# A ring of split weights placed 64 bytes higher in SBUF, in a two-block transformer kernel

## Chip, cores and metric

The kernel runs on one core of a Trainium2 chip, as one launch. The metric is the device time in microseconds; the program before is given by the median of three runs.

## The reference, cut to what matters

The input is one sequence of 512 tokens with 1024 features. It goes through two layers of a first model and one layer of a second, all in float32:

- layer 1: RMS norm with a modulation from `c`, a gated MLP with chunked causal spatial mixing (2 x 2048 wide), then a SwiGLU with 2816 hidden columns;
- keys and values shared by the layer behind, then layer 2: attention with forget gates over 16 heads, and another SwiGLU of the same size;
- the second model's layer: a chunked recurrent cell (4 heads), sparse attention over the 128 best keys chosen by an indexer (8 heads), an output product over 12 x 128 rows, a gate with a second input, and a last RMS norm.

What the change touches is common to all of it: each dense product `activation @ weight`, some two dozen weight matrices between 128 x 1024 and 1024 x 5632, read from HBM once.

## The kernel before

**Products in three parts.** Each dense product is done at fp32r speed but near float32 accuracy. Weight and activation are each split into a rounded part and the rest, and three matmuls are added up in PSUM: high by high, high by low, low by high (`products`, L1635, issues them at L1638, the line on which the profile books them). So each product has one operand out of the weight ring and one out of an activation tile.

**The weight ring.** `raw` (L149), four slots of 128 partitions x 4 x 256 floats (4 KB per partition each), takes the weights as they come from HBM. `w_hi` (L151) has the same shape. `w_lo` (L150) lies at the address of `raw` and is written over it in place. One *unit* fills one slot: `load_unit` (L392) waits on SP until PE has used the slot's last tenant (`w_used`) and issues the DMA at L396; `split_hi` (L854) on ScalarE copies `raw` to `w_hi` with rounding (L859); `split_lo` (L861) on GpSimd writes `w_lo = raw - w_hi` (L866); PE waits on `w_split`. There are 296 units, in 22 stages.

**Three layouts of a product.** Feature-major stages (`gemm`, L1641) hold the weight still in the array (LDWEIGHTS from the ring) and stream 512 tokens of the activation: 24 matmuls of 512 columns for a unit. Token-major stages hold the activation still and stream 256 columns out of the ring: 48 matmuls for a unit. The four output stages (`gemm_out`, L1738) use the slots as 2 x 512 floats and stream 512 columns out of the ring: 24 matmuls for a unit. In a few places a group is done in two halves of 256 tokens. Counted over the stages, 1,760 triples of matmuls have 512 columns and a ring operand, and 1,184 triples have 256: 8,832 matmuls.

**Addresses.** `place` (L137) hands out byte addresses within the partition, rising from 16512 (L134), in steps of 32, or takes one given by hand. `raw` and `w_lo` are at 16512, `w_hi` at 32896, `x_tok` at 49280, the split activations `hh` and `hl` at 65664 and 82048; every tile that is large or that PE reads stands at a multiple of 128 (L181 rounds up before the scratch tiles), and 128 bytes above a multiple of 256, except `gain_row` and what shares its place, which are at a multiple of 256. Within a tile PE reads pieces of 512 bytes or a multiple, so they keep that. One tile has pieces that do not: `mv` (L255), whose heads are 257 floats wide, so that the 16 pieces of one block row start 0 to 60 bytes above a multiple of 128 (L2090 reads them on PE, L1342 writes them on ScalarE). `xpad` (L271) is written by ScalarE from 12 bytes above such a multiple (L1330), and VectorE reads it at 4, 8 and 12 bytes above (L2587). The phase area behind everything begins at 127616 and must have 99 KB of room (L204 and the assertion under it); it has 99.34.

**Order of the work.** PE goes through the stages in a fixed order. ScalarE and GpSimd split one to two units ahead of PE. SP refills a slot as soon as PE is done with it, so three units (of 24 or 48 matmuls) lie between the refill and PE's return to the slot. The weights' modulation vectors are summed on VectorE beside the first stages.

Of the kernel before, what the change touches and what calls it, by code (L numbers as in the profile page):

```python
# [126 lines left out]
def build_program(nc, io):  # L127
    S = number_stages()
    ctx = ExitStack()
    with ctx:  # L130
# [4 lines left out]
        cursor = [base]  # L135

        def place(name, shape, dt=F32, at=None):  # L137

            size = int(np.prod(shape[1:])) * 4
            if at is None:  # L140
                at = cursor[0]
                cursor[0] += (size + 31) // 32 * 32
            return nc.alloc_sbuf_tensor_at(name, shape, dt, offset=at)

        K = 1024
        turn_d = nc.dram_tensor("turn_d", (5, 32, P), F32, kind="Internal").ap()

        ring_at = cursor[0]
        raw = place("raw", [P, RING, KU, COLS])  # L149
        w_lo = place("w_lo", [P, RING, KU, COLS], F32R, at=ring_at)  # L150
        w_hi = place("w_hi", [P, RING, KU, COLS], F32R)  # L151
        x_tok = place("x_tok", [P, NB, D])
        h_at = cursor[0]
        hh = place("hh", [P, DC, T], F32R)
# [2628 lines left out]
```

## Time and profile before

| | |
|---|---|
| three runs | 1916.91, 1917.83, 1919.65 us; median 1917.83 |
| the profiled execution | 1915.63 us |
| its span | 1913.9 us |
| granted TensorE clock, mean | 0.996 of full speed |
| PE busy | 1870.6 us (98%) |
| weight loads (PEld) busy, beside PE | 1578.0 us |
| GpSimd, VectorE, ScalarE busy | 957.2, 789.8, 731.7 us |
| DMA | 239.93 MB, mean 125 GB/s |

Span and device time differ by what lies around the first and last instruction (1.7 us here). PE's busy time is the time in which at least one matmul was in flight; since matmuls overlap, a matmul's own duration is longer than the distance from its start to the next one's. That distance is what each costs in a dense stretch. It is read from the start column of the timeline, or as count and total in a row that merges equal matmuls.

### The profile page before, as it was taken

How to read it: one execution, taken by the hardware profiler on the slowest of the kernel's cores; microseconds unless marked ns; L12 is line 12 of the kernel's file. 1: busy time of each engine (PE TensorE's matmuls, PEld its weight loads, DVE VectorE, ACT ScalarE, POOL GpSimd, SP SyncE). 2: the span in 40 equal slices, each digit the busy share in tenths (PEclk: the TensorE clock that was granted, in tenths of full speed). 3: DMA queues.
4: the chain of work that ended last, by engine and by line, in shares of the span. 5: the costliest groups of instructions: out<-in, count | busy, mean ns of one | idle time of the engine just before them, and what ended most of it. 6: DMA issues, size and time to landing. Idle time of an engine off the chain costs nothing. (4 is left out here: it accounts for less than half of the span.)

```text
span 1913.9 us, 26927 instructions
## 1 busy us (share of the span) xinstructions
PE 1870.6 (98%) x10342; PEld 1578.0 (82%) x10342; DVE 789.8 (41%) x1390; ACT 731.7 (38%) x1201; POOL 957.2 (50%) x552
## 2 busy tenths in 40 slices
PE   7999999999999999999999999999999999999998
PEld 4997888888888878978578888888886988876998
DVE  5676543544334235545744101000137871227223
ACT  4324324422221245455846222222254332458235
POOL 2535653555554445475533555554353444557652
PEclk9999999999999999999999999999999999999999
DMA  9554543565656422335522333333232334321232
GB/s 344 197 182 162 167 156 107 176 188 185 197 180 209 154 88 79 96 91 141 157 69 78 99 98 91 95 99 111 78 96 68 94 100 106 90 81 40 71 104 92
DMA packets 224057, 239.93 MB, mean 125 GB/s; under 512 B 15988, under 2 KB 183708, under 8 KB 223564
## 3 DMA queue, kind: packets, MB, share of 16 engines
q1 hardware_dynamic: 219124, 222.54, 37.9%
q10 hardware_dynamic: 4824, 15.88, 2.5%
q8 instruction: 75, 1.23, 0.3%
q14 instruction: 34, 0.28, 0.0%
HBM read 235.51 MB, written 2.87 MB: 125 GB/s over the span
## 5 line engine op out<-in xcount | busy, mean ns | idle before, releaser
L866 POOL TENSOR_TENSOR w_lo<-raw,w_hi 128x1024 fp32r<-128x1024 f32 (+1 forms) x296 | 719.3, 2444 | 489.1 <-ACT w_hi L859 473.8
L1638 PE MATMUL acc<-hh,w_hi 128*128 128x512 f32 (+1 forms) x1472 | 553.1, 376 | 7.8 <-POOL w_lo L866 3.6
L1638 PE MATMUL acc<-hh,w_lo 128*128 128x512 f32 (+1 forms) x1472 | 546.9, 372 | 0.0
L1638 PE MATMUL acc<-hl,w_hi 128*128 128x512 f32 (+1 forms) x1472 | 546.8, 371 | 0.0
L859 ACT ACTIVATE w_hi<-raw 128x1024 fp32r<-128x1024 f32 (+1 forms) x292 | 303.9, 1052 | 396.9 <-DMA raw<-in_ffn_w_down 153.7
L1638 PEld LDWEIGHTS acc<-hh,w_hi 128*128 128x128 f32 x1472 | 277.8, 189 | 66.1 <-issue 16.5
L1638 PEld LDWEIGHTS acc<-hh,w_lo 128*128 128x128 f32 x1472 | 277.8, 189 | 48.0
L1638 PEld LDWEIGHTS acc<-hl,w_hi 128*128 128x128 f32 x1472 | 278.1, 189 | 45.8
L2199 DVE SCALAR_TENSOR_TENSOR ada_wide<-ada_raw,c_act,ada_wide 128x1024 f32<-128x1024 f32 x84 | 157.3, 1872 | 148.1 <-DMA ada_raw<-in_ada_w 118.3
L1638 PE MATMUL acc<-w_hi,hh 128*128 128x256 f32 x672 | 190.9, 284 | 0.0
L1638 PE MATMUL acc<-w_hi,hl 128*128 128x256 f32 x672 | 190.4, 283 | 0.0
L1638 PE MATMUL acc<-w_lo,hh 128*128 128x256 f32 x672 | 190.4, 283 | 0.0
L1554 POOL TENSOR_TENSOR act_lo<-tmp,act_hi 128x512 f32 (+1 forms) x44 | 56.7, 1289 | 218.5 <-DVE act_hi L2490 218.5
L1638 PEld LDWEIGHTS acc<-w_hi,hh 128*128 128x128 f32 x672 | 129.1, 192 | 0.4 <-issue 0.2
L1638 PEld LDWEIGHTS acc<-w_lo,hh 128*128 128x128 f32 x672 | 129.1, 192 | 0.2
L1638 PEld LDWEIGHTS acc<-w_hi,hl 128*128 128x128 f32 x672 | 129.0, 192 | 0.0
L1219 ACT ACTIVATE tmp<-acc 128x512 f32<-128x512 f32 x44 | 26.3, 598 | 250.9 <-PE acc L1638 250.9
L2488 DVE TENSOR_TENSOR tmp<-acc,tmp 128x512 f32<-128x512 f32 x44 | 30.4, 691 | 222.4 <-ACT tmp L1219 222.2
L2509 DVE RECIPROCAL tmp<-tmp 128x512 f32<-128x512 f32 x16 | 53.5, 3346 | 52.6 <-ACT tmp L1243 52.6
L1638 PE MATMUL acc<-w_hi,act_hi 128*128 128x512 f32 x176 | 69.0, 392 | 0.0
L1638 PE MATMUL acc<-w_hi,act_lo 128*128 128x512 f32 x176 | 68.6, 390 | 0.0
L1638 PE MATMUL acc<-w_lo,act_hi 128*128 128x512 f32 x176 | 68.5, 389 | 0.0
(551 smaller groups left out, 2798.5 us busy)
## 6 DMA issues: line engine op xcount, KB each, us to landing
raw<-in_ffn_w_gu SPq DMA_DIRECT2D x176, 256.0 KB, 3.2
raw<-in_w_in SPq DMA_DIRECT2D x52, 512.0 KB, 3.6
ada_raw<-in_ada_w SPq DMA_DIRECT2D x50, 512.0 KB, 6.2
raw<-in_ffn_w_down SPq DMA_DIRECT2D x44, 512.0 KB, 3.7
raw<-in_a_w_in SPq DMA_DIRECT2D x32, 512.0 KB, 3.8
ada_raw<-in_ada_w ACTq DMA_DIRECT2D x30, 512.0 KB, 4.8
raw<-in_a_w_out SPq DMA_DIRECT2D x16, 512.0 KB, 3.7
ada_raw<-in_kv_ada_w SPq DMA_DIRECT2D x16, 512.0 KB, 5.4
```

The source lines that it names most:

```text
L859: act.activation(w_hi[:, s, part, :], raw[:, s, part, :], ACT.Copy).then_inc(w_split_hi, 1)
L866: eng.tensor_tensor(w_lo[:, s, part, :], raw[:, s, part, :], w_hi[:, s, part, :].bitcast(F32), ALU.subtract).then_inc(w_split, 1)
L1219: act.activation(tmp[:, j, :], sums(j)[:, 0, :], ACT.Silu).then_inc(sg_ready, 1)
L1554: pool.tensor_tensor(act_lo[:, ds(f, 1), :], tmp[:, 2 + j:3 + j, :], act_hi[:, ds(f, 1), :].bitcast(F32), ALU.subtract).then_inc(act_ready, 1)
L1638: ins = pe.matmul(out, w, x, start=first and n == 0, stop=last and n == len(pairs) - 1, skip_group_check=check)
L2199: dve.scalar_tensor_tensor(ada_wide[:], ada_raw[:, n % 2, :], c_act[:, k:k + 1], ada_wide[:], ALU.mult, ALU.add) \
L2488: dve.tensor_tensor(tmp[:, 2 + j, :], sums(j)[:, 1, :], tmp[:, j, :], ALU.mult).then_inc(acc_read["dve"], 1)
L2509: dve.reciprocal(tmp[:, c % 2, :], tmp[:, c % 2, :])
```

## The change

The first free address is moved up by 64 bytes before the ring is placed, and by another 192 behind the ring. `raw` and `w_lo` go from 16512 to 16576 and `w_hi` from 32896 to 32960: both now start 64 bytes above a multiple of 128. `x_tok` and everything behind it that takes its address from the cursor go up by 256 (`x_tok` to 49536, `hh` to 65920, the phase area to 127872), so these stand to 128 and to 256 as before; the room of the phase area becomes 99.09 KB.

```diff
@@ build_program
         turn_d = nc.dram_tensor("turn_d", (5, 32, P), F32, kind="Internal").ap()
 
+        cursor[0] += 64
         ring_at = cursor[0]
         raw = place("raw", [P, RING, KU, COLS])
         w_lo = place("w_lo", [P, RING, KU, COLS], F32R, at=ring_at)
         w_hi = place("w_hi", [P, RING, KU, COLS], F32R)
+        cursor[0] += 192
         x_tok = place("x_tok", [P, NB, D])
```

No instruction is added, removed or moved; only addresses differ.

## Rows read from the trace of the kernel before

**Rows 1.** The page's first part: busy time, share of the span, instructions.

```profile
PE 1870.6 (98%) x10342; PEld 1578.0 (82%) x10342; DVE 789.8 (41%) x1390; ACT 731.7 (38%) x1201; POOL 957.2 (50%) x552
```

**Rows 2.** Waits of PE, longest first: line waited for, total us, times, longest.

```profile
PE aux L1873 <- POOLq L1494: 5.9, 1, 5.9
...
PE acc L1638 <- POOL w_lo L866: 3.6, 4, 1.4
...
PE aux L1638 <- POOL w_lo L866: 1.7, 4, 0.5
```

**Rows 3.** PE groups by form: count, busy us, mean ns, idle before.

```profile
L1638 PE MATMUL acc<-hh,w_hi 128*128 128x512 f32 x1216 | 479.4, 394 | 2.2 <-issue 1.5 <-POOL hl L1500 0.7
...
L1638 PE MATMUL acc<-w_hi,hh 128*128 128x256 f32 x672 | 190.9, 284 | 0.0
...
L1638 PE MATMUL aux<-sq_hi,head_ones_r 128*128 128x512 f32 x16 | 6.2, 390 | 0.0
```

**Rows 4.** Timeline of PE, ten distances of a feature-major stage: start, us each.

```profile
1149.66 0.39 PE L1638 MATMUL acc<-hh,w_hi 128*128 128x512 f32 x1
...
1151.93 0.39 PE L1638 MATMUL acc<-hl,w_hi 128*128 128x512 f32 x1
```

**Rows 5.** Timeline of PE, ten distances of a token-major stage.

```profile
1499.82 0.28 PE L1638 MATMUL acc<-w_hi,hl 128*128 128x256 f32 x1
...
1501.02 0.28 PE L1638 MATMUL acc<-w_hi,hh 128*128 128x256 f32 x1
```

**Rows 6.** Timeline of PE, merged float32 matmuls that stream `mv` and `ws_t`'s partner.

```profile
1712.66 1.46 PE L2090 MATMUL ada_ps<-mv,m_s 128*128 128x257 f32 x6
...
249.79 1.05 PE L1920 MATMUL aux<-ws_t,v 128*128 128x128 f32 x8
```

**Rows 7.** Lines L2090, L1920, L2587, L1342, L1330: duration min/median/max in ns.

```profile
L2090 PE MATMUL ada_ps<-mv,m_s x24: 380/380/381, 1712.7 to 1731.8; 128*128 128x257 f32 x24
...
L1920 PE MATMUL aux<-ws_t,v x128: 269/275/276, 156.4 to 254.2; 128*128 128x128 f32 x128
...
L2587 DVE SCALAR_TENSOR_TENSOR tmp<-xpad,par_c,tmp x24: 750/752/2734, 1439.2 to 1491.0; 128x512 f32<-128x512 f32 x24
...
L1342 ACT ACTIVATE mv<-acc x4: 1026/1028/1030, 1494.4 to 1528.9; 128x1024 f32<-128x1024 f32 x4
...
L1330 ACT ACTIVATE xpad<-acc x4: 1022/1024/1026, 1437.5 to 1483.2; 128x1024 f32<-128x1024 f32 x4
```

**Rows 8.** Lines L859 and L866, the two splits: duration min/median/max in ns.

```profile
L859 ACT ACTIVATE w_hi<-raw x292: 615/1059/1112, 33.5 to 1893.1; 128x1024 fp32r<-128x1024 f32 x144, 128x512 fp32r<-128x512 f32 x2
...
L866 POOL TENSOR_TENSOR w_lo<-raw,w_hi x296: 1292/2398/3439, 34.6 to 1893.8; 128x1024 fp32r<-128x1024 f32 x146, 128x512 fp32r<-128x512 f32 x2
```

**Rows 9.** Timelines of SP, ACT and POOL in a feature-major stage (gu1).

```profile
1123.49 0.93 SPq L396 DMA_DIRECT2D raw<-in_ffn_w_gu  x2
...
1128.91 0.93 SPq L396 DMA_DIRECT2D raw<-in_ffn_w_gu  x2
...
1129.36 1.05 ACT L859 ACTIVATE w_hi<-raw 128x1024 fp32r<-128x1024 f32 x1
1132.75 1.06 ACT L859 ACTIVATE w_hi<-raw 128x1024 fp32r<-128x1024 f32 x1 [2.34 <-DMA raw<-in_ffn_w_gu]
...
1132.24 4.75 POOL L866 TENSOR_TENSOR w_lo<-raw,w_hi 128x1024 fp32r<-128x1024 f32 x2
```

**Rows 10.** Timelines of SP, ACT, POOL and PE in an output stage (fox_out).

```profile
1001.04 0.37 SPq L396 DMA_DIRECT2D raw<-in_b_w_o  x1
...
1004.66 1.06 ACT L859 ACTIVATE w_hi<-raw 128x1024 fp32r<-128x1024 f32 x1 [0.56 <-DMA raw<-in_b_w_o]
...
1005.80 2.39 POOL L866 TENSOR_TENSOR w_lo<-raw,w_hi 128x1024 fp32r<-128x1024 f32 x1 [3.11 <-ACT w_hi L859]
...
1008.24 0.50 PE L1638 MATMUL aux<-w_hi,og_hi 128*128 128x512 f32 x1 [0.43 <-POOL w_lo L866]
```

**Rows 11.** DMA issues into the ring: count, KB each, median us to landing.

```profile
raw<-in_ffn_w_gu SPq DMA_DIRECT2D x176, 256.0 KB, 3.2
raw<-in_w_in SPq DMA_DIRECT2D x52, 512.0 KB, 3.6
```

**Rows 12.** The page's costliest groups, weight loads: count, busy us, mean ns, idle before.

```profile
L1638 PEld LDWEIGHTS acc<-hh,w_hi 128*128 128x128 f32 x1472 | 277.8, 189 | 66.1 <-issue 16.5
...
L1638 PEld LDWEIGHTS acc<-w_hi,hh 128*128 128x128 f32 x672 | 129.1, 192 | 0.4 <-issue 0.2
```

## Prediction

> **What bounds the kernel now.** Four views, in this order. The page's first part: PE is busy for 1870.6 of 1913.9 us, so only 43.3 us are without a matmul in flight; no other engine is above 50% [rows 1]. The waits of PE say what those gaps wait for: of the ring's work, GpSimd's `w_lo` stands there with 3.6 and 1.7 us over 8 waits, and nothing else of it [rows 2]. The groups by form say what fills the rest: the products of L1638 with one operand out of the ring [rows 3]. The timeline, last, says what one of them costs. In a feature-major stage ten distances take 1151.93 - 1149.66 = 2.27 us, so 227 ns for 512 columns [rows 4]; in a token-major one 1501.02 - 1499.82 = 1.20 us, 120 ns for 256 [rows 5]. The reader is to see that the 394 and 284 ns of the groups are latencies, the 227 and 120 ns the price. Count times price: 5,280 x 227 + 3,552 x 120 ns = 1199 + 426 = 1625 us, 85% of the span. Whatever an address does to this distance is multiplied by 8,832; whatever it does elsewhere must first reach PE.
>
> **The two distances split.** 227 - 120 = 107 ns for 256 columns is 0.42 ns each, the 2.4 GHz level. What is left is fixed: 227 - 213.3 = 13.7 and 120 - 106.7 = 13.3 ns; I use 13.3. It does not depend on the operand's length, nor, by the same durations in both groups of 512 columns, on which tile it is: `sq_hi`, 384 bytes above a multiple of 512, has 390 ns like the others [rows 3].
>
> **The change, part by part.** Instructions, waits and queues: none added, removed or moved. So all of it is the price of an address.
>
> 1. *256 bytes more for everything behind the ring.* These tiles keep their place to 128 and to 256. Nearest row: `sq_hi`, which already stands at 384 to 512 where `hh` stood at 128 and now stands at 384, runs at the same 390 ns [rows 3]. Cost 0 on PE; on the vector engines there is nothing that tells the two places apart, 0 from both sides.
>
> 2. *PE reads a ring operand 64 bytes above a multiple of 128.* No ring read of the kernel before does that. The nearest rows are plain float32: `mv` is streamed from starts 0 to 60 bytes above such a multiple. Six of them merged take 1.46 us, less the last one's 0.38 that is (1.46 - 0.38) / 5 = 216 ns for 257 columns; `v`, on the multiple, has (1.05 - 0.275) / 7 = 111 ns for 128 [rows 6, 7]. At two columns' time each (2 x 257 / 2.4 = 214.2, 2 x 128 / 2.4 = 106.7) the fixed parts are 1.8 and 4.0 ns: off the grid it is no larger, and the 24 durations are 379 to 381 ns whatever the start [rows 7]. So I take 0. The ends: upward, the fixed part is paid twice, +13.3 ns x 8,832 = +117 us; downward, all that it has over float32's 1.8 ns goes, -11.5 x 8,832 = -102 us. No row excludes either, since neither the fp32r form nor a start of exactly 64 is among the rows. I take 0 since the only off-grid reads in the trace are free.
>
> 3. *ScalarE's split, `raw` to `w_hi`.* 1059 ns for 1024 elements on the grid; off it, ScalarE writes `mv` in 1028 and `xpad` in 1024 ns, both out of PSUM [rows 7, 8]. 0, with 0 to +0.05 us a unit as bounds from its own spread up to 1112 ns.
>
> 4. *GpSimd's split.* Median 2398 ns, largest 3439 [rows 8]; no off-grid GpSimd row exists. VectorE's nearest, `xpad` read at 4, 8 and 12 bytes off, has a minimum of 750 and a median of 752 ns, so the three starts are alike and its maximum is not a matter of start [rows 7]. I take 0; bounds 0 and +1.0 us a unit (every one as slow as the slowest).
>
> 5. *The DMA into `raw`.* 3.2 us to landing for a half unit of 512-byte rows, 3.6 for a unit of 1024-byte rows [rows 11]. All its destinations stand at 128 to 256 now and at 192 after. I take 0; as bounds nothing below and, above, the landing's own growth by a tenth, 0.3 us, and for the range a whole microsecond.
>
> **What hides 3 to 5, and where it doesn't.** In gu1 PE frees a slot every 1128.91 - 1123.49 = 5.42 us. The refill issued at 1123.49 is split by ScalarE at 1129.36 and by GpSimd in the first half of the pair that begins at 1132.24, done at 1134.6; PE is back at that slot 3 units after the issue, at 1139.7. Cover: 5.1 us; for the refill of 1128.91, done at 1137.0 and due at 1145.2, it is 8.2 [rows 9]. GpSimd's load there is 2 x 2.4 us of splits and one 1.3 us chunk in 10.9 us, so even +1.0 a split fits. No cover is left in the tails of the output stages: in fox_out the refill issued at 1001.04 is in ScalarE's hands at 1004.66, in GpSimd's from 1005.80 to 1008.19, and PE, which waited 0.43 us, starts at 1008.24 [rows 10]. Eight such waits are in the trace [rows 2]. So the bounds of 3 to 5 cost 8 x (0.05 + 1.0 + 0.3) = 10.8 us at most, or 8 x 0.3 = 2.4 us for the landing alone.
>
> **Sum.** 0 + 0 + 0 + 0 + 0 on the profiled execution's 1915.6 us. That execution is 2.2 us under the median of the three runs, which themselves lie 2.7 us apart (0.14%); against the median the forecast is 1917.8 us. About 0.2%, 3.8 us, is what a measurement of this kernel can tell from no change.
>
> **One rule that speaks against the change.** The rows show the landing at one place of the destination only, 128 above a multiple of 256, with 3.2 and 3.6 us [rows 11]; they say nothing on 192. The Trainium skill, "DMA: Bandwidth & Descriptors", section "How a descriptor splits into AXI transactions", says that a transaction starts at a 256-byte boundary and that bytes ahead of the start still cost beats. By that rule a 512-byte row goes from 20 to 22 beats and a 1024-byte row from 36 to 38, an estimate of 10% and 6% more; that is the fourth case below, and it alone would leave the sum within 0.2%.
>
> **The rivals.**
>
> *B, faster: the fixed part is a collision.* Each ring product overlaps a weight load with a stream (weight loads are busy 1578.0 us beside PE [rows 1]), and before the change both operands start at the same place to 128. If that is what the 13.3 ns are, moving one operand by half of 128 frees it. For: float32 products, with their 1.8 to 4.0 ns, show that no fixed part of this size is needed [rows 6]. Against: the distances are 227 and 120 ns wherever in the slot they read, and float32's `v` and `ws_t` also start at the same place to 128, and pay 4.0. Full price -102 us: 1816. It decides from 3.8 us / 8,832 = 0.43 ns a matmul; with one tenth of the full price, 1908. The Trainium skill's "TensorE: Matmul & The Clock Gate", section "Wait — 56ns, not 53.3ns?", gives 2.5 ns as the fixed part; an estimate by it would be 10.8 x 8,832 = 95 us less, 1822. The rows' 13.3 ns disagree with it as things stand.
>
> *C, slower: a ring read that starts at 64 costs an access more.* If PE fetches in pieces of 128 bytes, each read of 512, 1024 or 2048 bytes now touches one piece more. Place: all 8,832 products, through the weight load in feature-major stages, through the stream in the others. Point of decision again 0.43 ns a matmul. For: nothing off the grid by a whole 64 bytes has been seen in fp32r. Against: `mv`'s reads of 1028 bytes cross into a further piece from every start and pay nothing [rows 6, 7], and in feature-major stages the weight load of 189 ns [rows 12] has 227 ns to hide in. Full price +117 us: 2035; with one tenth, 1930.
>
> *D, slower: the supply.* Landing or splits grow as in the bounds and are felt only at the 8 bare waits: +2.4 to +10.8 us, 1920 to 1929.
>
> *Nothing new at all* (the operands' places to 64 and below are unchanged, so a chip that cares only for those sees no change) gives the forecast's own time and is part of it.
>
> **How the numbers follow.** Forecast 0.62; B 0.16, C 0.17, D 0.05, two fifths of D within 0.2%. Faster 0.16; same 0.62 + 0.02 = 0.64; slower 0.17 + 0.03 = 0.20. B and C have prices from a fraction of a nanosecond to the full one; I give each about half its chance below one tenth of its full price and half above. A range from 1908 to 1930 us then leaves out 0.08 on one side and 0.09 on the other, and holds D.
>
> **What the profile after would show.** Forecast: ten distances again 2.27 and 1.20 us, weight loads 189 and 192 ns [rows 12], `w_hi` 1059 and `w_lo` 2398 ns in the median, landings 3.2 and 3.6 us, PE's waits for `w_lo` about 5 us in all. B: 2.16 to 2.26 us over ten feature-major distances, in every stage alike. C: 2.28 or more, or in token-major stages alone if the stream counts and the weight load doesn't; PEld longer. D: the distances as before, landings of 3.5 us and more, and PE's wait for `w_lo` over 8 us. Two things would make the forecast wrong: a fixed part that differs from 13.3 ns by half a nanosecond, or a difference between the forms, with weight-still and stream-from-ring moving apart.

## The result and the profile after

The changed kernel takes 1932.12 us (median of three runs, 1931.83 to 1934.86) against 1917.83. The ratio is 1.0084 [1.0071, 1.0098]: slower by 14.3 us, and outside the range forecast. The profiled span grew by 16.2 us, 1913.9 to 1930.1. The mean granted clock is 0.997 of full speed after 0.996, so nothing of this is the clock's.

The page's first part of the kernel after, beside [rows 1]:

```profile
PE 1885.7 (98%) x10342; PEld 1568.5 (81%) x10342; DVE 790.1 (41%) x1390; ACT 731.1 (38%) x1201; POOL 958.1 (50%) x552
```

PE has 15.1 of the 16.2 us. GpSimd has 0.9 us more and nobody waits for it, as the waits of PE after show (columns as in [rows 2]; `w_lo` stands there with 4.3 and 1.4 us where it had 3.6 and 1.7):

```profile
PE aux L1875 <- POOLq L1496: 5.9, 1, 5.9
...
PE acc L1640 <- POOL w_lo L868: 4.3, 6, 1.4
...
PE aux L1640 <- POOL w_lo L868: 1.4, 4, 0.4
```

The lines of the two splits after, beside [rows 8], and, in the fence behind, the page's DMA issues and weight loads, beside [rows 11, 12]:

```profile
L868 POOL TENSOR_TENSOR w_lo<-raw,w_hi x296: 1291/2405/3402, 34.1 to 1909.9; 128x1024 fp32r<-128x1024 f32 x146, 128x512 fp32r<-128x512 f32 x2
...
L861 ACT ACTIVATE w_hi<-raw x292: 615/1059/1111, 33.0 to 1909.2; 128x1024 fp32r<-128x1024 f32 x144, 128x512 fp32r<-128x512 f32 x2
```

```profile
L1640 PEld LDWEIGHTS acc<-hh,w_hi 128*128 128x128 f32 x1472 | 277.5, 189 | 74.5 <-issue 16.9
...
L1640 PEld LDWEIGHTS acc<-w_hi,hh 128*128 128x128 f32 x672 | 126.0, 188 | 0.4 <-issue 0.2
...
raw<-in_ffn_w_gu SPq DMA_DIRECT2D x176, 256.0 KB, 3.3
raw<-in_w_in SPq DMA_DIRECT2D x52, 512.0 KB, 3.6
```

Splits and landings are as they were, and so are the weight loads of feature-major stages; those of token-major stages went from 192 to 188 ns. What changed is the distance from one matmul to the next. Timelines of PE after, first and eleventh start of three stretches, a feature-major stage, an output stage and a token-major stage:

```profile
1157.82 0.39 PE L1640 MATMUL acc<-hl,w_hi 128*128 128x512 f32 x1
...
1160.15 0.39 PE L1640 MATMUL acc<-hh,w_lo 128*128 128x512 f32 x1
...
1364.62 0.39 PE L1640 MATMUL ms<-w_hi,act_hi 128*128 128x512 f32 x1
...
1366.91 0.39 PE L1640 MATMUL aux<-w_lo,act_hi 128*128 128x512 f32 x1
...
1514.74 0.28 PE L1640 MATMUL acc<-w_lo,hh 128*128 128x256 f32 x1
...
1515.92 0.28 PE L1640 MATMUL acc<-w_hi,hl 128*128 128x256 f32 x1
```

Ten distances: 2.33 us where there were 2.27 [rows 4]; 2.29 in the output stage; 1.18 where there were 1.20 [rows 5]. Feature-major products became slower and token-major ones faster, which no case of the prediction allowed.

To price this, the starts of all ring products are sorted into four forms. The mean distance to the next start is taken over those below 300 ns (512 columns) or 160 ns (256), which leaves real waits out.

| form | products | held | streamed | before | after | count x difference |
|---|---|---|---|---|---|---|
| feature-major, 512 columns | 3,648 | ring | activation | 227.1 ns | 233.4 | +22.8 us |
| output stages, 512 | 1,632 | activation | ring | 227.2 | 229.0 | +3.0 |
| token-major, 256 | 2,784 | activation | ring | 119.9 | 117.1 | -7.9 |
| feature-major in halves, 256 | 768 | ring | activation | 119.8 | 115.3 | -3.5 |
| sum | 8,832 | | | | | +14.4 us |

The table gives +14.4 us, against +14.3 in the medians and +16.2 in the spans. The agreement with the medians is closer than the method: it leaves out waits and whatever PE does besides, and in the runs below it lies up to 6.3 us from the medians.

### The profile page after: what moved, and what is told of

Same layout as the page of the kernel before. It is cut to its first block and busy times, and to the rows that moved or that the text cites. A ratio compares the mean times of both kernels' runs of the same rounds, so it can differ in the third digit from the quotient of the medians.

```text
span 1930.1 us, 26927 instructions
## 1 busy us (share of the span) xinstructions
PE 1885.7 (98%) x10342; PEld 1568.5 (81%) x10342; DVE 790.1 (41%) x1390; ACT 731.1 (38%) x1201; POOL 958.1 (50%) x552
## 5 line engine op out<-in xcount | busy, mean ns | idle before, releaser
L1640 PE MATMUL acc<-hl,w_hi 128*128 128x512 f32 (+1 forms) x1472 | 552.4, 375 | 0.0
L2201 DVE SCALAR_TENSOR_TENSOR ada_wide<-ada_raw,c_act,ada_wide 128x1024 f32<-128x1024 f32 x84 | 156.1, 1859 | 148.6 <-DMA ada_raw<-in_ada_w 118.6
```

Source lines behind the costliest of these rows:

```text
L1640: ins = pe.matmul(out, w, x, start=first and n == 0, stop=last and n == len(pairs) - 1, skip_group_check=check)
L2201: dve.scalar_tensor_tensor(ada_wide[:], ada_raw[:, n % 2, :], c_act[:, k:k + 1], ada_wide[:], ALU.mult, ALU.add) \
```

## The experiments

Every time is a median beside the kernel before on the same chip, and ratios carry a 95% interval. "fm512, wide, tm, fm256" are the four forms of the table, in ns; before has 227.1, 227.2, 119.9, 119.8. "Sum" is count x difference over the four. In the runs below in which 512-column products get slower, the sum comes out 2.5 to 6.3 us above the difference of the medians. Part of that is waiting that gets shorter: the distances of ring products above the bounds fall by 2.5 us in all in e2_ring128 and by 3.9 in e4_ring96.

**e1_all64: everything up by 64 bytes.** Does a product mind its own place, or the place of its two operands to each other?

```diff
+        cursor[0] += 64
         ring_at = cursor[0]
```

> Only the first addition of the change stands (64 bytes), so ring and activations all go up by 64 and keep their distance modulo 128. Theory R (what counts is the place of the operand in the array relative to the operand that streams, modulo 128): distances as before the change, 227 ns for feature-major products of 512 columns and 120 ns for 256 columns; 1918 us. Theory S (what counts is each operand's own place; a read that starts off a multiple of 128 costs or saves by itself): feature-major 233 ns or more, and the 256-column forms change too; 1932 us or more.

Measured: 227.2, 233.3, 119.0, 119.8; sum +7.8 us; 1921.61 us, ratio 1.002 [1.001, 1.0029]. Timelines of PE, a feature-major stage and an output stage:

```profile
1151.79 0.39 PE L1639 MATMUL acc<-hh,w_lo 128*128 128x512 f32 x1
...
1154.06 0.39 PE L1639 MATMUL acc<-hh,w_hi 128*128 128x512 f32 x1
...
1359.80 0.39 PE L1639 MATMUL aux<-w_hi,act_hi 128*128 128x512 f32 x1
...
1362.13 0.39 PE L1639 MATMUL aux<-w_lo,act_hi 128*128 128x512 f32 x1
```

With ring and `hh` both at 64 above a multiple of 128, the feature-major stage keeps its 2.27 us, so a place off the grid is free. The output stage goes to 2.33. I had not meant to touch it: L181 rounds up before the scratch tiles, so the phase area moved by 128 while the ring moved by 64. The slip helps, as the two came 64 bytes apart. The same holds for `xw`, held and moved by 128, with `hh` streamed and moved by 64: its distances, mostly 227 ns before, went to between 230 and 236, and in the changed kernel, where both move by the same 256, most stayed at 227. The time lies between the 1918 us of theory R and the 1932 of theory S because the ring and the phase area came apart. All this asks for the relative place.

**e2_ring128, e3_ring32, e4_ring96: the ring alone by another step.** The room behind is filled up to 256 each time.

```diff
-        cursor[0] += 64
+        cursor[0] += 128
...
-        cursor[0] += 192
+        cursor[0] += 128
```

For e3_ring32 the two numbers are 32 and 224, for e4_ring96 96 and 160.

> Ring up by 128, everything behind it by 256. Both R and S with a period of 128: as before, 227 and 120 ns, 1918 us. If the period is 256 or the distance between tiles counts in full (theory T): something else than 227 and 120 ns, and a time between 1908 and 1940 us.

> Ring up by 32, everything behind it by 256. R or S with pieces of 64 bytes: something between before and the change, or as before if only the half of 128 in which an operand starts counts: 227 and 120 ns, 1918 us. If any start off a multiple of 128 costs the same (S as a crossing): feature-major 233 ns, 1932 us.

> Ring up by 96, everything behind it by 256. If the relation is symmetric in the sign of the offset: the distances of the run with 32, within 1 ns. If a streaming or loading order makes it one-sided: another value than with 32 in at least one form by 2 ns or more. S as a crossing: 233 ns in feature-major, 1932 us.

| | fm512 | wide | tm | fm256 | sum, us | median, us | ratio |
|---|---|---|---|---|---|---|---|
| e2_ring128 | 232.6 | 232.8 | 118.8 | 118.6 | +25.2 | 1938.71 | 1.0106 [1.0089, 1.0123] |
| e3_ring32 | 233.3 | 233.3 | 116.8 | 118.3 | +22.8 | 1935.89 | 1.009 [1.0073, 1.0106] |
| e4_ring96 | 234.3 | 233.4 | 120.0 | 118.4 | +35.3 | 1946.77 | 1.0148 [1.0131, 1.0165] |

A step of 128 is no return to the grid: e2_ring128, whose operands all stand at multiples of 128, is slower than the change. The period, if there is one, is longer than 128. e3_ring32 comes near the 233 ns and 1932 us that its expectation gave for a crossing, but e1_all64, with both operands off the grid and 227.2 ns, had ruled a crossing out. e4_ring96 was to give the distances of e3_ring32 if the relation were symmetric in the sign of the offset; its token-major products take 120.0 ns and not 116.8, so it is not symmetric. And 64 is the kindest of the four steps.

**b1_bench: PE alone.** PE repeats blocks of 24 products with two fixed operands, nothing else running; the start of one block to the start of the next, over 24, is the distance.

```diff
+            for t in range(24):
+                ins = pe.matmul(acc[:, 1, 0:512], w[:, 0:128], x[:, 8:520], start=True, stop=True)
```

> Nothing of the reference is computed but a copy of x: PE alone runs blocks of 24 equal products, each block with one distance (byte address of the streamed operand minus that of the operand held, modulo 512) from 0 to 480 in steps of 32, for 512, 256 and 128 columns in fp32r, and a few in plain float32. Theory R (the relative place decides): the distance from start to start is 227 ns at 0, and about 233 at 192 with 512 columns, 120 at 0 and about 114 at 192 with 256 columns; moving both operands by the same 32, 64, 128 or 256 bytes changes nothing; plain float32 does not depend on it. Theory S (own place): 512 columns with both moved by 64 take 233 ns. Theory U (the other engines' traffic is needed for it): 227 and 120 ns in all blocks.

Timeline of PE. Streamed minus held is 0, 32, 64 and 96 bytes on L61 to L67; 224, 256 and 288 on L75 to L79; for 256 columns 0, 32 on L93, L95 and 192, 224 on L105, L107; L171 holds at 64 and streams at 256; L181 is plain float32, of which every product leaves two records:

```profile
18.01 5.60 PE L61 MATMUL acc<-moving,still 128*128 128x512 f32 x24
23.45 5.77 PE L63 MATMUL acc<-moving,still 128*128 128x512 f32 x24
29.06 5.67 PE L65 MATMUL acc<-moving,still 128*128 128x512 f32 x24
34.56 5.77 PE L67 MATMUL acc<-moving,still 128*128 128x512 f32 x24
...
56.99 5.76 PE L75 MATMUL acc<-moving,still 128*128 128x512 f32 x24
62.59 5.63 PE L77 MATMUL acc<-moving,still 128*128 128x512 f32 x24
68.05 5.77 PE L79 MATMUL acc<-moving,still 128*128 128x512 f32 x24
...
107.19 3.04 PE L93 MATMUL acc<-moving,still 128*128 128x256 f32 x24
110.06 3.00 PE L95 MATMUL acc<-moving,still 128*128 128x256 f32 x24
...
124.26 2.89 PE L105 MATMUL acc<-moving,still 128*128 128x256 f32 x24
126.99 3.00 PE L107 MATMUL acc<-moving,still 128*128 128x256 f32 x24
...
234.34 5.76 PE L171 MATMUL acc<-moving,still 128*128 128x512 f32 x24
239.94 5.65 PE L173 MATMUL acc<-moving,still 128*128 128x512 f32 x24
...
261.98 10.52 PE L181 MATMUL acc<-moving_f,still_f 128*128 128x256 f32 x48
272.34 10.52 PE L183 MATMUL acc<-moving_f,still_f 128*128 128x256 f32 x48
```

How to read it: (23.45 - 18.01) / 24 = 226.7 ns at 0; (34.56 - 29.06) / 24 = 229.2 at 64; (62.59 - 56.99) / 24 = 233.3 at 224; (68.05 - 62.59) / 24 = 227.5 at 256, the value of 0 again. L171 has (239.94 - 234.34) / 24 = 233.3 at 256 - 64 = 192. From the starts of the single products, without the first few of a block:

| streamed minus held, bytes | 0 | 32 | 64 | 96 | 128 | 160 | 192 | 224 | 256 |
|---|---|---|---|---|---|---|---|---|---|
| 512 columns, ns | 226.7 | 233.3 | 228.9 | 233.6 | 233.3 | 234.1 | 233.3 | 233.3 | as 0 |
| 256 columns, ns | 120.0 | 117.7 | 117.8 | 120.1 | 118.8 | 117.5 | 113.3 | 118.4 | as 0 |

It goes on to 480 with the same values, and moving both operands by 32, 64, 128 or 256 leaves 227. Products of 128 columns take 111.7 ns at every difference; plain float32 takes (272.34 - 261.98) / 48 = 215.8 a record at the six differences tried, all multiples of 64. So the distance hangs on streamed minus held modulo 256, and needs neither DMA nor other engines. This table also answers for the kernels: the change puts ring products that hold the ring at -64, that is 192, and the others at +64. For 512 columns it gives 233.3 and 228.9 ns where the kernel has 233.4 and 229.0. In e2_ring128 it gives 233.3 for both (232.6 and 232.8 measured), in e3_ring32 233.3 at 224 and at 32 (233.3 and 233.3), and in e4_ring96 234.1 at 160 and 233.6 at 96 (234.3 and 233.4). For 256 columns it is less exact: 113.3 at 192 where the changed kernel has 115.3.

**e5_behind256: the rest of the change alone.**

```diff
         w_hi = place("w_hi", [P, RING, KU, COLS], F32R)
+        cursor[0] += 256
         x_tok = place("x_tok", [P, NB, D])
```

> The ring stays where it was, only what lies behind it goes up by 256 (the other half of the change alone). If the relation has a period of 256 or less: as before, 227 and 120 ns, 1918 us. If its period is 512: other values in all forms, and by the run with 128 and the one with 96 and 32 a time of 1930 to 1945 us.

Measured: 227.1, 227.0, 119.9, 119.8; sum -0.1 us; 1916.4, ratio 1.0 [0.999, 1.001]. The 256 bytes behind the ring cost nothing. Part 1 of the prediction stands, and all of the loss belongs to the ring.

**e6_hi_only, e7_lo_only: one ring of the two.**

```diff
+        cursor[0] += 64
         w_hi = place("w_hi", [P, RING, KU, COLS], F32R)
+        cursor[0] += 192
```

and for e7_lo_only

```diff
+        cursor[0] += 64
         ring_at = cursor[0]
...
+        cursor[0] += 192
         w_hi = place("w_hi", [P, RING, KU, COLS], F32R)
```

> raw and w_lo stay, w_hi goes up by 64, everything behind by 256. Theory R with each pair on its own: products with w_hi have the distances of the change (233 ns feature-major), and those with w_lo have those of the run in which only the part behind moves; the time lies between that run and 1932 us.

> raw and w_lo go up by 64, w_hi and everything behind by 256. Relative to the activations w_hi is where it was before the change, w_lo 192 below. Theory R: two of three products as before (227 ns), the third, and whichever neighbour loads its weights beside it, as in the change; about 1918 + (1932 - 1918) / 3 = 1923 us. If only ScalarE's, GpSimd's or the DMA's place mattered: as the change, 1932 us.

| | fm512 | wide | tm | fm256 | sum, us | median, us | ratio |
|---|---|---|---|---|---|---|---|
| e6_hi_only | 232.6 | 233.3 | 118.9 | 118.0 | +25.5 | 1939.18 | 1.0114 [1.0095, 1.0133] |
| e7_lo_only | 231.1 | 231.9 | 118.7 | 117.9 | +17.3 | 1931.37 | 1.007 [1.0051, 1.0089] |

Timeline of PE in e7_lo_only, ten distances of a feature-major stage:

```profile
1157.80 0.40 PE L1640 MATMUL acc<-hh,w_lo 128*128 128x512 f32 x1
...
1160.11 0.39 PE L1640 MATMUL acc<-hh,w_hi 128*128 128x512 f32 x1
```

One product in three is off, and if each paid for itself the mean would rise by 6.3 / 3 = 2.1 ns. It rises by 4.0 over the stages, and 2.31 us over ten distances here. In e6_hi_only, with two of three off, it is 5.5 and not 4.2. A product off its place disturbs its neighbours as well: in e7_lo_only the distance behind the product with `w_lo` is 235.2 ns, and behind the other two, whose own difference is 0, it is 228.8 and 229.4 where it was 227. The output stages, at +64 for a part of their products, take 231.9 in e7_lo_only and 233.3 in e6_hi_only, more than the 229.0 that the change has at +64 for all of them. Moving both rings, as the change does, is milder than moving `w_hi` alone; from moving `w_lo` alone it can't be told apart (1.0084 [1.0071, 1.0098] and 1.007).

Both times were missed. e6_hi_only was expected below 1932 us and took 1939; e7_lo_only was expected at 1923 and took 1931, which is the number given there for a cause in ScalarE, GpSimd or the DMA. What speaks against that cause is b1_bench, where PE is alone, and e6_hi_only, which loses more with `raw` and `w_lo` left in place.

**b2_fine: steps of four bytes.** The bench again, blocks of 20, and blocks in which both operands alternate between two places.

```diff
-                ins = pe.matmul(acc[:, 1, 0:512], w[:, 0:128], x[:, 8:520], start=True, stop=True)
+                ins = pe.matmul(acc[:, 1, 0:512], w[:, 0:128], x[:, 1:513], start=True, stop=True)
```

> Nothing of the reference but a copy of x: blocks of 20 equal fp32r products on an otherwise idle core, distances 0 to 252 bytes in steps of 4, with 512 and 256 columns. Theory R: 226.7 ns at 0 and 233.3 at 192 (512 columns), 120.0 and 113.3 (256 columns), as in the coarse run; between the steps of 32 other values, at 4 bytes about 236.7. Last blocks: both operands alternate by 64 bytes, in step and against each other. If the pair that counts is an operand streamed and the operand loaded for the product behind it (they are read at the same time), then in step costs the mean of the distances at 64 and 192 (about 231 ns) and against each other 227 ns; if it is the two operands of one product, the other way round.

Timeline of PE: differences 0, 4, 8, 12 bytes on L61 to L67.

```profile
18.35 4.72 PE L61 MATMUL acc<-moving,still 128*128 128x512 f32 x20
22.90 4.89 PE L63 MATMUL acc<-moving,still 128*128 128x512 f32 x20
27.63 4.82 PE L65 MATMUL acc<-moving,still 128*128 128x512 f32 x20
32.29 4.74 PE L67 MATMUL acc<-moving,still 128*128 128x512 f32 x20
36.87 4.79 PE L69 MATMUL acc<-moving,still 128*128 128x512 f32 x20
```

4.73 / 20 = 236.5 ns at 4 bytes, 233 at 8, 229 at 12, against 227.5 at 0 in the same rows. Over all steps 512 columns lie between 226.7 (at 28, 60, 108, 156 and 252 too) and 240 (100, 120, 132, 196, 244), and none is better than 0. For 256 columns the least is 113.3 to 113.6, at 16 and at 192, the most 122.8, at 84. There is no simple rule in the difference. Alternating both operands by 64 bytes, in step, takes about 232 at 512 columns, and against each other 233.1. The expectation had 227 for one of the two and about 231 for the other, whichever pair counts, and neither came. In step, the difference within each product is always 0, so a product's own two reads are not all of it. Another pair is at hand, as the weights of the next product are loaded while this one streams; a feature-major stage of the kernel before shows it:

```profile
499.88 0.39 PE L1638 MATMUL acc<-hl,w_hi 128*128 128x512 f32 x1
499.88 0.19 PEld L1638 LDWEIGHTS acc<-hh,w_lo 128*128 128x128 f32 x1
```

But against each other, this pair always has difference 0, and it takes 233.1. Which pair counts is not settled.

**e8_mix64: a prediction of the table, on another tile.** The held `mix` and `pt` tiles go up by 64 bytes, so 672 products get 192.

```diff
-        mix_hi = place("mix_hi", [P, 12, T], F32R, at=ph)
+        mix_hi = place("mix_hi", [P, 12, T], F32R, at=ph + 64)
```

`mix_lo`, `pt_hi` and `pt_lo` likewise.

> The kernel before with the held activations of mix_out and of ple's second product (mix_hi, mix_lo, pt_hi, pt_lo) 64 bytes higher and the ring where it was: streamed minus held is 192 modulo 256 for 672 products of 256 columns. Theory R: 113.3 ns instead of 120.0 for these, -6.7 x 672 = -4.5 us, about 1913 us, and nothing else changes. Theory S: 120 ns or more, 1918 us or slower.

Measured: 227.1, 227.1, 119.0, 119.8; sum -2.6 us; 1912.57 against 1916.15, ratio 0.9984 [0.9975, 0.9993]. The time is the one expected, the distance is not quite: the `mix` products take 115.7 ns in the mean instead of 113.3, with 113.3 to 114.8 up to 1803 us and 117.8 from 1809 to 1833. In e1_all64 the same products stood at 192 too, and its token-major mean is the same 119.0. Timeline of PE:

```profile
1799.73 0.28 PE L1638 MATMUL acc<-w_lo,mix_hi 128*128 128x256 f32 x1
...
1800.87 0.28 PE L1638 MATMUL acc<-w_hi,mix_lo 128*128 128x256 f32 x1
```

1.14 us over ten distances, where the token-major stage of [rows 5] has 1.20. An address alone, with no ring moved, makes products faster.

**e10_slots0, e9_slots192, e11_slots16: the ring shifted by stage.** Each slot gets 256 bytes of room, and only token-major stages use it shifted: by 0 (the control), 192 or 16 bytes. Feature-major and output stages keep 0. To find the room, `sel_raw` and `gate_parts` move into places that are dead by then, with one more GpSimd wait, alike in all three.

```diff
+SLOT = 1088
+SHIFT = 48
...
+        def ring_slot(ring, st, s):
+            at = SHIFT if st.token_major and not st.wide else 0
+            return ring[:, s, at:at + KU * COLS].rearrange("p (k n) -> p k n", k=KU)
```

`SHIFT` counts floats: 0, 48, 4.

> Control for the next: each ring slot gets 256 bytes of room behind it (to make it, sel_raw lies in gain_row's place and gate_parts 87 KB into the phase area, with one more wait of GpSimd before the first mask of the sparse attention); all slots stay where they are modulo 256. Theory R: 227 and 120 ns everywhere, 1916 to 1919 us. Theory S has no reason for anything else either.

> The same layout, but token-major stages use the slots 192 bytes higher, all other stages as before: streamed minus held is 192 modulo 256 for the 2,784 products in which 256 columns stream out of the ring, and 0 for the rest. Theory R: 113.3 ns instead of 120.0 for these, -6.7 x 2,784 = -18.6 us, less what the starts of units take: 1898 to 1903 us. Theory S (a ring read off a multiple of 128 costs by itself): 1918 us or slower.

> As the run with token-major slots 192 bytes higher, but 16 bytes higher instead: streamed minus held is 16, for which the fine blocks showed 113.3 ns too. Theory R: 113.3 ns for up to 2,784 products, 1898 to 1905 us; if the rhythm at 16 is left less easily than that at 192, nearer to 1898, if more easily, up to 1912. Theory S or a cost of ScalarE, GpSimd or the DMA for an address off 32: 1918 us or slower.

| | fm512 | wide | tm | fm256 | sum, us | median (before), us | ratio |
|---|---|---|---|---|---|---|---|
| e10_slots0 | 227.2 | 227.1 | 119.9 | 119.9 | +0.1 | 1916.32 (1917.87) | 0.9993 [0.9984, 1.0002] |
| e9_slots192 | 227.1 | 227.1 | 115.3 | 119.8 | -13.0 | 1905.27 (1917.87) | 0.9936 [0.9922, 0.9949] |
| e11_slots16 | 227.2 | 227.1 | 117.4 | 119.8 | -7.1 | 1913.47 (1915.78) | 0.9983 [0.9974, 0.9992] |

Timelines of PE, ten distances at the same stage, e9_slots192 first and e10_slots0 in the second fence:

```profile
1503.32 0.28 PE L1646 MATMUL acc<-w_hi,hl 128*128 128x256 f32 x1
...
1504.45 0.28 PE L1646 MATMUL acc<-w_hi,hh 128*128 128x256 f32 x1
```

```profile
1503.84 0.28 PE L1646 MATMUL acc<-w_lo,hh 128*128 128x256 f32 x1
...
1505.04 0.28 PE L1646 MATMUL acc<-w_hi,hl 128*128 128x256 f32 x1
```

1.13 against 1.20 us. e9_slots192 beats both kernels, though it misses the 1898 to 1903 us expected, and its control shows that the room does nothing by itself. At 113.3 ns everywhere it would gain 6.6 x 2,784 = 18.4 us, and it has 12.6 in the medians. By stretch its distances are 117.8 ns from 40 to 87 us, 113.3 at 110, 117.8 at 764 to 787, 113.3 to 114.5 at 1480 to 1503, 117.8 at 1568, and about 113 in most of 1768 to 1885: one difference, two values. The changed kernel has them too, at +64: 113.3 ns from 41 to 81 us and 117.8 from 92 us on. e11_slots16 misses even the upper end of what was expected, 1912 us: in no stretch do its token-major products take the 113.3 ns of the fine blocks, but 116.7 up to 130 us and again in most of 1780 to 1900, and 118.6 to 118.8 between 765 and 1585. Its splits are as before (medians 1060 and 2401 ns).

**b3_kick: the same block, entered in different ways.** One matmul of another length (the kick, 256 to 480 columns) stands ahead of each block of 24.

```diff
+            pe.matmul(acc[:, 3, 0:320], w[:, 0:128], x[:, 0:320], start=True, stop=True)
             for t in range(24):
```

> Nothing of the reference but a copy of x: blocks of 24 equal fp32r products of 256 columns at distances 192, 16, 0 and 64, each behind one product of another length (256 to 480 columns, distance 0), so that the block begins at another moment relative to the stream before it. Theory L (the two reads fall into a rhythm that depends on how they enter, and stays): at 192 some blocks keep 113.3 ns and some 117.8 to their end. Theory M (one rhythm a distance, and the 117.8 ns in the full kernel come from other engines or from the alternation of three operands): all blocks at 192 end at 113.3 ns whatever stands ahead of them. At 0: 120.0 in all, by both.

Timeline of PE, blocks of 24 products of 256 columns: at 192 behind a kick of 320 (L68) and of 416 (L77), at 16 behind 416 (L101) and 480 (L107), at 0 (L110). A row covers 23 distances and the last product's 0.28 us:

```profile
24.84 2.88 PE L68 MATMUL acc<-moving,still 128*128 128x256 f32 x24
...
33.55 2.99 PE L77 MATMUL acc<-moving,still 128*128 128x256 f32 x24
...
57.37 2.88 PE L101 MATMUL acc<-moving,still 128*128 128x256 f32 x24
...
63.23 3.01 PE L107 MATMUL acc<-moving,still 128*128 128x256 f32 x24
66.20 3.03 PE L110 MATMUL acc<-moving,still 128*128 128x256 f32 x24
```

(2.88 - 0.28) / 23 = 113 ns and (2.99 - 0.28) / 23 = 118 ns for the very same instructions; the starts give 113.3 and 117.8. At 192 five of eight kicks end in 113.3 and three in 117.8, and a block keeps what it fell into. At 16 three of eight end in 113.3, one in 116.7 and four in 118.6. At 0 all are 120.0, at 64 all 117.8. So what comes before a stretch can choose between lasting rhythms, and the two that b3_kick has at 192 are the two of e9_slots192, which gets about two thirds of its gain. What puts a stretch of the kernel into one or the other was not tested.

## Why the prediction was wrong

**The bound was right.** PE's distances set the time, and whatever moves them is multiplied by 8,832: their sum is +14.4 us, the medians differ by 14.3.

**Part 2 failed**, in its sentence "I take 0 since the only off-grid reads in the trace are free". Those reads are plain float32, for which b1_bench shows no such dependence (215.8 ns a record at six differences); the ring products are fp32r, and in them the distance does move. And the question was put wrongly: I asked where an operand stands to 128, where the runs show that it matters how far the two operands stand apart, modulo 256. The trace of before could not tell, since all its ring products have difference 0. That the fixed part does not depend on the tile was true because of that only: `sq_hi`, at 384 to 512, stands at the same 128 to 256 as `hh`. The missing term is +22.8 + 3.0 - 7.9 - 3.5 = +14.4 us. It lies within the bounds of -102 and +117 us, but I cut the range at a tenth of each, for which no row gave a reason, and gave the two together a third of the chance.

**Rival B** looked at the right two operands, the held and the streamed one, with the wrong sign, period and spread; that two reads meet is not shown. For 512 columns nothing better than the common start was found, so it is not the common start that costs; the period is 256 and not 128; and "in every stage alike" fell, since the forms moved apart by +6.3 and -2.8 ns. Gains were found for 256 columns alone.

**Rival C** had the sign, and its price of a tenth, 1930 us, was nearest to what came. That is luck: the tenth was picked and not worked out. Its mechanism fell in e1_all64: reads that start at 64 pay nothing when the other operand does as well, and e2_ring128 pays 232.6 to 232.8 ns for 512 columns with everything on the grid of 128.

**Parts 1, 3, 4 and 5 held.** e5_behind256 gives 1.0 [0.999, 1.001] for part 1. Its nearest row, `sq_hi`, was weaker than I took it for: in the changed kernel that group has 394 ns after 390 and a median distance to the next start of 231 ns after 227, though its own difference is still 0; in e5_behind256 that median is 227. The two kernels differ by the ring's 64 bytes alone, so this too comes with the ring, presumably through the products around it. The splits stayed at 1059 ns and went from 2398 to 2405, the waits for `w_lo` are 5.7 us after 5.3, and landings went from 3.2 to 3.3 us for rows of 512 bytes and stayed at 3.6 for 1024. The Trainium skill's "DMA: Bandwidth & Descriptors", section "How a descriptor splits into AXI transactions", would have made these 10% and 6% longer by the estimate in the prediction; the landings here are 3% and 0% longer, at the 0.1 us to which the profile gives them. The section speaks of the bytes that are fetched, while here the side written to has moved, and no run separates the transfer from the rest of a landing, so this does not refute the rule. Rival D fell with them.

**The last sentence of the prediction** named what would break it, "a difference between the forms, with weight-still and stream-from-ring moving apart". The forms did move apart, but by the number of columns and not by what is held: 512 columns got slower in both layouts (+6.3 and +1.8 ns), 256 columns faster in both (-4.5 and -2.8). I had it as a sign to watch, and no case with a price.

## What to carry to other kernels

In dense fp32r products with a weight load for each, look at the address of the streamed operand minus that of the held one, modulo 256: nothing was found better than 0 for 512 columns and than 192 for 256, and a ring that serves both can be shifted by stage (0.9936 [0.9922, 0.9949] here). When every row of a trace has one value of a quantity, the trace says nothing about that quantity, and a range should be left wide there instead of being cut at a tenth. Before moving one operand, list which operands meet in each product, and count their differences rather than their alignments.

## What the runs showed of the hardware

- The distance of fp32r products depends on the difference of two addresses: 226.7 to 240 ns at 512 columns, 113.3 to 122.8 at 256, 111.7 throughout at 128, with no other engine or DMA at work. The Trainium skill's "SBUF — State Buffer", section "Who interferes with whom", says that PE never waits on anyone. The bench does not speak against it, since no other engine is at work there, and shows that PE's own distance still moves by 6% with an address.
- The fixed part of 13.3 ns is no constant: 512 columns have 13.4 at difference 0 (226.7 - 213.3) and 20 at 192, and 256 columns have 13.3 and 6.6. In plain float32 it is 2.5 a record of 256 columns (215.8 - 213.3).
- More than one rhythm exists for the same products of 256 columns, kept to the end of a block of 24 in b3_kick: 113.3 and 117.8 ns at 192, and 113.3, 116.7 and 118.6 at 16. In the changed kernel 113.3 and 117.8 also stand at +64.
- Not settled: what inside PE or its reads of SBUF makes these values, and which pair of reads counts (b2_fine speaks against a product's own two alone, and against the next product's weights alone). Every statement above on the cause is that the distance follows the difference of the addresses; that it is two reads in each other's way was only argued.
